# Transfers reordered in an eight-core encoder block: input first, V ahead of use, copies spread, tables in one transfer, longer lags

## The edit

- x tile 0 is loaded first, then the gain row, x tile 1 and the constants; the mask of dilated attention comes at step 3. The V weight is loaded after two tiles are normalised, the second q and k weight at step 2.
- NLAG 3 to 4, DLAG 10 to 11, VLAG 8 to 9; rings of q, k and V from 4, 5, 4 to 5, 6, 6 buffers. From step 10 the V of chunk m - 1 is loaded at step m, where it was that of chunk m - 2.
- The stores of `aT` go from every step of 8 to 15 to every third step of 8 to 29, the conversions from 12 in stage one (every second step) to 8 (every third) and 16 in stage two; bias tables are loaded in two halves at two steps, and the tables are stored at four steps.
- The rotary tables are stored four times over in memory, in the layout of a chunk, and read back in one transfer per chunk, where it was four.
- A unit of stride 1 is arranged in two halves of 2048 columns, where it was 8 parts of 512.

The diff, cut to its core:

```diff
-NLAG = 3
-DLAG = 10
-VLAG = 8
+NLAG = 4
+DLAG = 11
+VLAG = 9
...
-    cs_d = nc.dram_tensor("cs_keep", [2, 32, SEQ], F32).ap()
+    cs_d = nc.dram_tensor("cs_keep", [NG, 4, 32, 2, 512], F32).ap()
...
-        kr = Ring("k", 5, at)
-        qr = Ring("q", 4, at)
-        vr = Ring("v", 4, at)
+        kr = Ring("k", 6, at)
+        qr = Ring("q", 5, at)
+        vr = Ring("v", 6, at)
...
             def keep_cs(half, tab):
                 w.wait_ge("cso", half, tab)
-                dst = cs_d[tab].rearrange("f (q h j) -> q h f j", q=4, h=2)
                 for q in range(4):
-                    e.dma_start(out=dst[q, half], in_=cst_out[2 * half + tab][32 * q:32 * q + 32, :]).then_inc(
+                    src = cst_out[2 * half + tab][32 * q:32 * q + 32, :].unsqueeze(1).broadcast_to([32, 4, 512])
+                    e.dma_start(out=cs_d[2 * q + half, :, :, tab, :].rearrange("r f j -> f r j"), in_=src).then_inc(
                         cso_out.up(("cs_kept",), by=16), 16)
...
-                    for r in range(4):
-                        e.dma_start(out=cs[i][32 * r:32 * r + 32, :, :], in_=cs_d[:, :, 512 * n:512 * n + 512].rearrange("a f t -> f a t")).then_inc(
-                            cs_in[i].up(("cs", dc), by=16), 16)
-
-            def arrange(u, cols, key):
-                if key[1] >= 24 and key[1] % 8 >= 3:
-                    w.wait_ge("qkd", key[1] - 3)
-                j = key[1] % 3
-                if key[1] >= 8:
-                    w.wait_ge("arranged", u - 1)
+                    e.dma_start(out=cs[i][:, :, :], in_=cs_d[n].rearrange("r f a t -> (r f) a t")).then_inc(cs_in[i].up(("cs", dc), by=16), 16)
+
+            def arrange(u, part, cols):
+                j = 2 * (u % 2) + part
+                w.wait_ge("arranged", u - 1)
...
-                if g == 0:
-                    arrange(u, slice(512 * n, 512 * n + 512), ("qkd", dc))
+                if g == 0 and n in (3, 7):
+                    arrange(u, n // 4, slice(2048 * (n // 4), 2048 * (n // 4) + 2048))
                 elif n == 7:
-                    arrange(u, slice(0, SEQ), ("qkd", dc))
-
-            for t in range(3):
-                load_norm_x(t)
-            for t in range(3, 7):
-                load_norm_x(t)
+                    arrange(u, 0, slice(0, SEQ))
+
+            load_norm_x(0)
+            e.dma_start(out=gmix[:], in_=grows_d[0:1, :].partition_broadcast(128)).then_inc(gmix_in.up(("gmix",), by=16), 16)
+            load_norm_x(1)
+            e.dma_start(out=identb[:], in_=identb_d[:, :]).then_inc(const_in.up(by=16), 16)
+            e.dma_start(out=cst[:], in_=cst_d[:, :]).then_inc(const_in.up(("const",), by=16), 16)
+            for t in range(2, 7):
+                load_norm_x(t)
             for m in range(N_NA + NLAG + 1):
-                if 2 <= m <= N_NA + 1:
+                if 2 <= m < 10:
                     load_v(m - 2)
+                if m == 10:
+                    load_v(8)
+                if 10 <= m <= N_NA:
+                    load_v(m - 1)
...
-                if m == 8:
-                    load_bias(1)
-                if 8 <= m < 16:
-                    keep_aT(m - 8)
+                if m in (8, 9):
+                    load_bias(1, m - 8)
+                if 8 <= m < 32 and m % 3 == 2:
+                    keep_aT((m - 8) // 3)
...
# GpSimd: V weight, second q and k weight, conversions
-            e.dma_start(out=wv[:], in_=wNV_d.rearrange("p (k n) -> p k n", k=8)).then_inc(wv_in.up(("wv",), by=16), 16)
-            e.dma_start(out=wqk[1][:], in_=wN_d[1].rearrange("p (k n) -> p k n", k=8)).then_inc(wqk_in[1].up(("wqk", 1), by=16), 16)
...
-                if 8 <= m < 32 and m % 2 == 1:
-                    convert((m - 9) // 2)
+                if 10 <= m < 32 and m % 3 == 1:
+                    convert((m - 10) // 3)
...
-                    if dc % 4 == 3:
-                        convert(11 + dc // 4)
-                if dc == N_DIL:
-                    convert(23)
+                if 5 <= dc <= 50 and dc % 3 == 2:
+                    convert(8 + (dc - 5) // 3)
...
# TensorE, scores of dilated attention
-                if g == 0:
-                    for k in range(max(n - 1, 0), min(n + 2, 8)):
-                        w.wait_ge("qkd", 8 * u + k)
-                else:
-                    w.wait_ge("qkd", 8 * u + 7)
+                w.wait_ge("qkd", u, 0)
+                if g == 0 and n >= 3:
+                    w.wait_ge("qkd", u, 1)
```

More of the change, by code:

```diff
@@ L302, in build_program @@
                 wqk = [sb(phn, f"wqk{i}", [128, 8, 256], BF16) for i in range(2)]
-                qT = [sb(phn, f"qT{i}", [128, 512], BF16) for i in range(4)]
-                kT = [sb(phn, f"kT{i}", [128, 4, 128], BF16) for i in range(5)]
-                vv = [sb(phn, f"vv{i}", [128, 4, 192], BF16) for i in range(4)]
+                qT = [sb(phn, f"qT{i}", [128, 512], BF16) for i in range(5)]
+                kT = [sb(phn, f"kT{i}", [128, 4, 128], BF16) for i in range(6)]
+                vv = [sb(phn, f"vv{i}", [128, 4, 192], BF16) for i in range(6)]
                 bz = [sb(phn, f"bz{i}", [128, 2, 480], F32) for i in range(2)]
@@ L347, in build_program @@
         const_in = sem("const_in")
+        gmix_in = sem("gmix_in")
+        dmask_in = sem("dmask_in")
         pos_in = sem("pos_in")
@@ L353, in build_program @@
         v_out = [sem(f"v_out{i}") for i in range(2)]
-        vv_in = [sem(f"vv_in{i}") for i in range(4)]
+        vv_in = [sem(f"vv_in{i}") for i in range(6)]
         yst_out = [sem(f"yst_out{i}") for i in range(2)]
@@ L359, in build_program @@
         cs_in = [sem(f"cs_in{i}") for i in range(2)]
-        qkd_in = [sem(f"qkd_in{i}") for i in range(3)]
+        qkd_in = [sem(f"qkd_in{i}") for i in range(4)]
         wpost_in = [sem(f"wpost_in{i}") for i in range(3)]
@@ L406, in sp_program @@
             w = Waiter(e, at)
[L407 to L410, removed]
             def load_norm_x(t):
@@ L432, in keep_cs, with load_bias @@
                 w.wait_ge("cso", half, tab)
-                dst = cs_d[tab].rearrange("f (q h j) -> q h f j", q=4, h=2)
                 for q in range(4):
-                    e.dma_start(out=dst[q, half], in_=cst_out[2 * half + tab][32 * q:32 * q + 32, :]).then_inc(
+                    src = cst_out[2 * half + tab][32 * q:32 * q + 32, :].unsqueeze(1).broadcast_to([32, 4, 512])
+                    e.dma_start(out=cs_d[2 * q + half, :, :, tab, :].rearrange("r f j -> f r j"), in_=src).then_inc(
                         cso_out.up(("cs_kept",), by=16), 16)
-            def load_bias(p):
+            def load_bias(p, hi):
                 if p >= 2:
-                    for hi in range(2):
-                        w.wait_ge("biased", 32 * (p - 2) + 31, hi)
+                    for k in range(2):
+                        w.wait_ge("biased", 32 * (p - 2) + 31, k)
                 if p == 1:
@@ L446, in load_bias @@
                         w.wait_ge("free", "an", NT - 1 - j)
-                for hi in range(2):
-                    e.dma_start(out=bias[p % 2][:, hi], in_=rpbx_d[2 * p + hi].rearrange("p (i c) -> p i c", i=4)).then_inc(
-                        bias_in[p % 2].up(("bias", p), by=16), 16)
+                e.dma_start(out=bias[p % 2][:, hi], in_=rpbx_d[2 * p + hi].rearrange("p (i c) -> p i c", i=4)).then_inc(
+                    bias_in[p % 2].up(("bias", p), by=16), 16)
             def keep_v(n):
@@ L498, in arrange @@
                                         in_=AB[64 * k + 32 * hi:64 * k + 32 * hi + 32, half, cols]).then_inc(
-                                qkd_in[j].up(key, ("arranged", u), by=16), 16)
+                                qkd_in[j].up(("qkd", u, part), ("arranged", u), by=16), 16)
             def arrange_after(dc):
@@ L519, in sp_program @@
                         load_norm_x(4 * (m + 1) + j + 3)
-                if m == 0:
-                    load_bias(0)
+                if m < 2:
+                    load_bias(0, m)
+                if m == 3:
+                    e.dma_start(out=dmask[:], in_=dmask_d[:, :]).then_inc(dmask_in.up(("dmask",), by=16), 16)
                 if 1 <= m < 9:
                     keep_v(m - 1)
-                if m == 8:
-                    load_bias(1)
-                if 8 <= m < 16:
-                    keep_aT(m - 8)
+                if m in (8, 9):
+                    load_bias(1, m - 8)
+                if 8 <= m < 32 and m % 3 == 2:
+                    keep_aT((m - 8) // 3)
                 if m in (9, 11):
                     load_pos((m - 9) // 2)
[L530 to L535, removed]
+                if 16 <= m < 20:
+                    keep_cs((m - 16) // 2, m % 2)
+                if m in (12, 14, 20, 22):
+                    load_bias(m // 8 + 1, m % 4 // 2)
                 if m >= NLAG + 2:
@@ L608, in pool_program @@
             e.dma_start(out=wqk[0][:], in_=wN_d[0].rearrange("p (k n) -> p k n", k=8)).then_inc(wqk_in[0].up(("wqk", 0), by=16), 16)
```

(15 more changed lines are left out.)

## The program it belongs to

```python
a = rms_norm(h, g_mix[i])
qa, ka, va, qd, kd, vd, gate_na, gate_dil = jnp.split(a @ w_in[i], split_points, axis=-1)
y_na = merge(neighborhood_attention(heads(qa, 8), heads(ka, 8), heads(va, 8), rpb[i]))
y_dil = merge(dilated_attention(rotary(heads(qd, 12), positions),
                                rotary(heads(kd, 12), positions), heads(vd, 12)))
mixed = (jax.nn.sigmoid(gate_na) * (y_na @ w_branch_na[i])
         + jax.nn.sigmoid(gate_dil) * (y_dil @ w_branch_dil[i]))
h = h + mixed @ w_out[i]
c = rms_norm(h, g_mlp[i])
h = h + jnp.square(jax.nn.relu(c @ w_up[i])) @ w_down[i]
e = rms_norm(h, g_ple[i])
h = h + jax.nn.sigmoid(e @ w_ple_gate[i]) * (p[i] @ w_ple_proj[i])
return rms_norm(h, g_final)
```

## Baseline

| What | Value |
|---|---|
| Time before, median of 3 runs | 2513.72 us (2512.61 to 2555.62) |
| The profiled execution: time | 2518.28 us |
| The profiled execution: span of the slowest core (core 7) | 2517.2 us |
| Spans of the eight cores | 2483.3 to 2517.2 us |
| TensorE (PE) matmul busy | 2170.9 us, 86% |
| VectorE (DVE) busy | 1026.2 us, 41% |
| ScalarE (ACT) busy | 895.3 us, 36% |
| GpSimd (POOL) busy | 684.3 us, 27% |
| DMA, mean over the span | 154 GB/s |

### Profiler output for the unedited kernel

How to read it: one execution, slowest core, us unless ns; L and a number is a source line. 1 busy time by engine, 2 the same in 40 slices (tenths; PEclk the granted TensorE clock), 3 DMA queues, 4 the chain that set the end, 5 groups by cost and what they waited for, 6 DMA issues and landing times.

```text
span 2517.2 us, 38093 instructions; the slowest of 8 cores (2483.3 to 2517.2 us)
## 1 busy us (share of the span) xinstructions
PE 2170.9 (86%) x13040; PEld 1076.2 (43%) x13040; DVE 1026.2 (41%) x1462; ACT 895.3 (36%) x1424; POOL 684.3 (27%) x681
## 2 busy tenths in 40 slices
PE   3786678568896772999999999999999999999797
PEld 1443334234553451444444444444444444444343
DVE  3665556434583461331431531531431432432322
ACT  2564657404343452231430430431431431422312
POOL 3441223364275322210410410400400401401203
PEclk9998889788998995999999999999999999999898
DMA  6638877566666646744374374374374273363240
GB/s 180 187 112 206 186 141 105 105 121 123 131 121 130 124 87 158 260 168 151 117 245 157 129 236 153 118 237 156 109 251 151 101 268 134 116 238 139 95 170 34
DMA packets 101964, 387.09 MB, mean 154 GB/s; under 512 B 13328, under 2 KB 44048, under 8 KB 72976
## 3 DMA queue, kind: packets, MB, share of 16 engines
q1 hardware_dynamic: 93520, 347.42, 43.2%
q0 software_dynamic: 8256, 37.23, 10.1%
HBM read 370.44 MB, written 63.96 MB: 173 GB/s over the span
## 4 chain that ended last, share of the span: by engine, by line
PE 70%; DMA 8%; SPq 7%; issue 5%; ACT 3%; POOL 3%; DVE 3%; DVEq 0%; ACTq 0%; POOLq 0%
PE bank L1054 18%; PE bank L1066 17%; PE bank L1024 4%; PE bank L1029 4%; PE bank L1080 4%; PE bank L1092 4%; SPq L497 4%; DMA s_vv<-v_keep 4%; PE bank L817 3%; PE bank L893 2%; PE bank L1035 2%; PE bank L907 2%; PE bank L827 2%; DMA s_xb<-x 2%; POOL s_AB L681 1%
## 5 line engine op out<-in xcount | busy, mean ns | idle before, releaser
L1054 PE MATMUL bank<-s_cT,s_slot 128*128 128x512 bf16 x2048 | 445.9, 380 | 0.0
L1066 PE MATMUL bank<-s_slot,s_uT 128*128 128x512 bf16 x2048 | 443.3, 379 | 0.0
L1054 PEld LDWEIGHTS bank<-s_cT,s_slot 128*128 128x128 bf16 x2048 | 201.0, 98 | 243.3 <-issue 3.4
L1066 PEld LDWEIGHTS bank<-s_slot,s_uT 128*128 128x128 bf16 x2048 | 200.4, 98 | 241.6
L1541 DVE TENSOR_TENSOR s_uT<-s_sg 128x512 bf16<-128x512 f32 x256 | 177.2, 692 | 278.0 <-ACT s_sg L1298 278.0
L750 POOL TENSOR_SCALAR s_stat<-s_stat 128x1 f32<-128x1 f32 x96 | 27.7, 289 | 960.4 <-ACT s_junk L1262 956.9
L1519 DVE TENSOR_TENSOR s_hh<-bank,s_hh 128x512 f32<-128x512 f32 x128 | 88.5, 691 | 435.0 <-PE bank L1066 383.7
L1262 ACT ACTIVATE s_junk<-s_hh 128x1024 bf16<-128x1024 f32 x96 | 101.3, 1056 | 461.6 <-DVE s_hh L1519 429.9
L1298 ACT ACTIVATE s_sg<-bank 128x512 f32<-128x512 f32 x256 | 152.9, 597 | 300.6 <-PE bank L1054 299.8
L681 POOL TENSOR_TENSOR s_AB<-s_t 128x512 bf16<-128x512 f32 x96 | 171.1, 1805 | 207.6 <-DVE s_t L1437 114.1
L893 PE MATMUL bank<-s_aT,s_wdl 128*128 128x512 bf16 x768 | 200.2, 409 | 12.8 <-DVE s_t L1437 12.8
(11 more groups left out here) (102 smaller groups left out, 2684.1 us busy)
## 6 DMA issues: line engine op xcount, KB each, us to landing
s_slot<-wSb SPq DMA_DIRECT2D x192, 1024.0 KB, 5.0
wSb<-wS POOLq DMA_DIRECT2D x24, 1024.0 KB, 11.9
s_cs<-cs_keep SPq DMA_DIRECT2D x192, 128.0 KB, 3.9
s_xb<-x SPq DMA_DIRECT2D x32, 512.0 KB, 4.4
s_hh<-x SPq DMA_DIRECT2D x8, 2048.0 KB, 20.6
out<-s_hh SPq DMA_DIRECT2D x32, 512.0 KB, 9.6
s_bias<-rpbx SPq DMA_DIRECT2D x8, 1472.0 KB, 14.5
aT_keep<-s_aT SPq DMA_DIRECT2D x8, 1024.0 KB, 13.3
```

The costliest lines, as they stand in the source:

```text
L1054: m = e.matmul(bk[:, :], lhsT=wu[:, fc % 4, kc, :], rhs=cT[:, kc, :], start=(kc == 0), stop=(kc == 7))
L1066: m = e.matmul(bks[tt][:, :], lhsT=uT[:, fc, tt * 128:(tt + 1) * 128], rhs=wd[:, k, :], start=(fc == 0), stop=(fc == 31))
```

## Forecast, written ahead of the run

The prediction took TensorE to be short of work for lack of transfers in the first 1000 us, the rest unchanged. Its terms, 50 + 10 + 20 - 8 = 72 us, gave about 2442 us, range 2405 to 2480 us.

## Timing with the edit

The edit saved 3.0% of the run time.

| What | Before | Changed |
|---|---|---|
| Median of 4 runs each | 2513.16 us | 2437.76 us |
| Ratio to before, 95% interval | 1 | 0.9701 (0.9676 to 0.9727) |
| Spans of the eight cores in the profile | 2483.3 to 2517.2 us | 2396.2 to 2436.3 us |

The change is 3% faster, about 75 us. Some executions of nearly every kernel here were slowed on one die at a lower clock; the ratios leave them out, the medians don't, so kernels are compared by ratio.

A forecast was written before the change was run, and what follows sets the result against it.

The forecast's parts named there:

- V, 50 us: First 1000 us: TensorE's 72.9 us of waits for V are hidden by longer lag and earlier request; 50 us gained.
- this covers every one of these waits: Loads of V requested about three steps ahead instead of one, some 10 us each, hide all 8 waits, at most 16.5 us.
- next limit: Not all the time waiting for V comes back, because ScalarE was already busy for 69.2 of 100 us.
- The start, 10 us: Kernel start: with x loaded first, TensorE begins 12 us earlier than 28.3 us; 10 us gained.
- and to keep 10: Kernel start: of the 12 us by which TensorE begins earlier, 10 us remain as gain.
- The kd waits, 20 us: Strided units of dilated attention: one more chunk of lag, about 9 us, covers each of four waits, 35.4 us; 20 us gained.
- The warning: Dilated attention: the next unit's rotation still waits for the same copy, so part returns as waits for s_t, 33.8 us already.
- Drain, 6 us: Each lag lengthens a fill or drain; one more drained chunk costs some 6 us.
- arrangement, 2 us: Dilated attention: the coarser arrangement of stride 1 units costs 2 us.
- the other side: ScalarE, t tiles and rotation take over nearly all V and kd waits, lags cost 15 us: 2500 us; 0.18 within 2%.

## Afterwards

### Why the prediction was right in time and wrong in its terms

The forecast was 2442 us, 2405 to 2480; 2437.76 us were measured. It summed 50 us for V, 10 for the start, 20 for the waits for kd (the rearranged keys of dilated attention), minus 8 for drain and a coarser arrangement. That the sum came out is luck. Two errors cancelled: terms taken from TensorE's own wait lines were too large, and the terms for the transfers, which carry most of the gain, were left out, near zero or had the wrong sign. What did hold is that the change acts in the first 1000 us: the time from the first gate matmul on was 1515.6 us before and 1513.5 us after.

**The main cause of the 75 us.** It is the lighter load on the DMA side, in both stages at once: fewer copies beside stage one, and in stage two, where a part of these copies went, the same tables and rotated q and k moved in fewer and larger transfers. No one part does it. Alone, the lags with early V gave 11 us, the spread copies -6 us (1.0023 of the time before, 0.9990 to 1.0056, so nothing clear), the one-transfer tables with the arrangement in halves 21 us, a sum of about 26 of the 75. Taken out of the changed kernel, the tables with the arrangement cost 62 us, the spreading 34 us, the early V with its lag 13 us. That is more than 75 together: each is worth most where the others are in.

The traces say where. Stage one, from the last V projection to the last neighbourhood product, was 298.2 us before; the spreading alone took off 23 us and the lags with early V 14 us, which nearly makes up the 256.7 us of the changed kernel. Dilated attention was 462.0 us before and 426.7 us after, but the lags alone made it 2 us shorter, the spreading alone 13 us longer and the tables with the arrangement 11 us shorter: nothing in sum. That gain is there only when the parts are together. Spreading moves four conversions into dilated attention; there they raised VectorE's wait for tables from 33.8 to 72.9 us with four table transfers per chunk, and it was 27.4 us in the changed kernel with one. Whether fewer requests on SyncE's queue or larger transfers on the DMA engines make the difference isn't shown. Nor is why dilated attention was 11 us longer with four of the conversions back in stage one.

The input first, the bias tables in halves and the stores of the tables at four steps were in no run by themselves. With the copies bunched again in the changed kernel stage one took 283.5 us, and with the lags and early V alone 284.5 us, so there they brought nothing clear.

**V, 50 us.** The prediction took TensorE's 72.9 us of waits for V as covered by the longer lag and the earlier request, and most of them as time gained. The step that failed is "this covers every one of these waits" taken as time. It does cover them: they fell to 1.3 us with the lags and early V alone. But stage one became only 14 us shorter and the kernel 11 us faster, since the DMA engines were 1.00 and 0.95 busy in the two stretches of 50 us from 200 us on before, and 1.02 and 1.04 with the lags, and when V no longer waited, the positions did (VectorE 22.6 us, before 3.5). Stage one reached 256.7 us only with copies taken out of it, and with the copies bunched it was 283.5 us again. The prediction named the copies in half a sentence and gave them no term; its next limit, a busy ScalarE, was not the one that came: from 300 to 400 us ScalarE went from 69.2 to 83.39 of 100 us.

**The start, 10 us.** With the first x tile ahead of constants and weights, TensorE was to begin 12 us earlier. It began at 19.8 us instead of 28.3, 8.5 us earlier. The tile no longer held it up, but the programs of TensorE, VectorE and ScalarE still wait for the constants ahead of their first tile, and that load is now the first step of the chain, 11.65 us. The step that failed in full is "and to keep 10". The first projection came at 37.03 us instead of 39.81, because x tiles still had to come in, and the last of the 32 tiles was transposed at 163.8 us instead of 164.2. What sets that stretch is not its first tile.

**The kd waits, 20 us.** The step that failed is that a chunk of lag covers these 35.4 us of waits with only part returning. Nearly all of it returned: GpSimd, which rotates the next unit, waited 91.9 us for the arranged copy with and without the longer lag, and TensorE's waits for kd and for the rotary products together went from 82.0 to 78.9 us. With the two old lags of dilated attention, the changed kernel was 10 us faster, give or take 8, not slower. The warning was in the prediction, that the next rotation waits for the same copy, but was priced at less than half.

**Drain, 6 us, and arrangement, 2 us, against.** The sign of the drain term holds, its size is some 4 us: from the last rotary product to the last product with V it was 52.9 us before, 57.4 us in the changed kernel and 53.3 us in it with the old lags. The arrangement in halves was counted as a cost, and the tables in one transfer not at all. Put back alone, the 8-part arrangement cost 12 us and the four table transfers 34 us, both together 62 us. The sign was wrong for the one, a term was missing for the other.

**Against the other side.** The prediction's case for 2500 us was that ScalarE, the rotary products and the rotation take over what V and kd give back. The kernel with the lags and early V alone went that way: it took 0.9956 of the time before, some 2502 us, with the positions and the rotary products as what took over.

### What to carry to other kernels

A wait line says who is waiting, not what is scarce: where the DMA share stood near 1, asking for one tile earlier handed its wait to the next transfer (72.9 us of waits gone, 11 us gained). Moving copies out of that stretch shortened it by 23 us even with the waits for V left in. Before moving them, look at the queue and the waits of the stretch that receives them; there the number and size of the transfers per step decided whether the moved copies were free. Before lengthening a lag, look whether something else, here the next unit's rotation, waits for the same event.

### What was not expected of the hardware

An issue on SyncE's queue is not of fixed length. The same copy of 32 partitions took 0.59 us to issue most of the time, and 2.41 to 3.33 us for four of five issues in a row from 616 us on in the run with four table transfers and 8 arrangement parts. Of its 160 issues of the copy, 13 took over 1.5 us, and 12 of these began within 15 us of a conversion's issue on GpSimd's queue. In stage one a single issue took 10.23 us before and 12.68 us with the lags and early V alone. A queue with some 7 us of issues in a step of about 8 has no room for that: everything it has still to ask for comes later by as much.
